# Two stacked blocks in float32, weights split in high and low parts: the order of the matmuls inside a wide tile, a wide first attention projection, and the place of two squares

### Which function is being tuned?

```python
def swa_sink_attention(h, w_qkv, q_gain, k_gain, sinks, w_o):
    qkv = h @ w_qkv                      # 256 x 1024 @ 1024 x 1536
    q, k, v = ...                        # 16 query heads, 4 key heads, 64 wide
    q = rmsnorm(q, q_gain)
    k = rmsnorm(k, k_gain)
    scores = einsum(q, band(k)) * scale + alibi, masked to a window of 128
    p = softmax([scores, sink])[..., :-1]
    return einsum(p, band(v)) @ w_o

def swiglu_ffn(h, w_gate_up, w_down):    # 1024 -> 2 x 2816 -> 1024
    g, u = split(h @ w_gate_up)
    return (silu(g) * u) @ w_down

# second_block: w_in has seven outputs of 1024, then two branches, w_out,
# and m = square(relu(u @ w_mlp_up)) @ w_mlp_down, 1024 -> 4096 -> 1024,
# with rms_norm ahead of and behind the mixer and the feed-forward
```

### What was edited?

`blocks` takes wide tiles one block at a time: high, low, high, low. The twelve tiles of the first attention's projection (`qkv`, 96 blocks) turn from narrow to wide; ScalarE gets twelve more copies (`spill_head`) and VectorE twelve more sums (`sum_head`), and a new semaphore `headed` tells of the scaled tile. In the stage `out2` ScalarE squares tile 6 ahead of the rounding of the next weights, and for the norm `mpre` it squares tiles 6 and 7 straight from PSUM, ahead of their copies.

```diff
-for _name in ("bx", "up0", "dn0", "up1", ...
+for _name in ("bx", "up0", "dn0", "qkv", "up1", ...
...
         def q_bank(t):
-            return bank[t if t < 4 else 2 + t % 2][:, 0:TOK]
+            return bank[t if t < 4 else 2 + t % 2][:, 0:2 * TOK]
...
             def blocks(slot, X, tiles, dst, first, last, at=0):
                 narrow = dst[:, 0:TOK]
-                for i0 in range(0, len(tiles), 2):
-                    pair = [(i, tiles[i]) for i in range(i0, min(i0 + 2, len(tiles)))]
+                step = 1 if dst.shape[1] == 2 * TOK else 2
+                for i0 in range(0, len(tiles), step):
+                    pair = [(i, tiles[i]) for i in range(i0, min(i0 + step, len(tiles)))]
...
+            def spill_head(t):
+                act.wait_ge(piece_done, 4 * B0["qkv"] + t + 1)
+                act.activation(spill[:, t % 4, :], q_bank(t)[:, TOK:2 * TOK], ACT.Copy).then_inc(spilled, 1)
...
-            def scale_head(t):
-                dve.wait_ge(piece_done, 4 * B0["qkv"] + t + 1)
-                dve.tensor_tensor(qkv[:, t, :], q_bank(t), rbc[:], ALU.mult).then_inc(emptied, 1)
+            def sum_head(t):
+                dve.wait_ge(spilled, S0["qkv"] + t + 1)
+                dve.tensor_tensor(qkv[:, t, :], q_bank(t)[:, 0:TOK], spill[:, t % 4, :], ALU.add)\
+                   .then_inc(emptied, 1)
+            def scale_head(t, summed=False):
+                if not summed:
+                    sum_head(t)
+                if t == 0:
+                    rms(NORM["mix1"])
+                dve.wait_ge(emptied, T0["qkv"] + t + 1)
+                dve.tensor_tensor(qkv[:, t, :], qkv[:, t, :], rbc[:], ALU.mult).then_inc(headed, 1)
...
                 if t < 7:
                     spill_tile(n, t % 4)
-                    next_weights(n)
-                if t < 7:
+                    if t < 6:
+                        next_weights(n)
                     act.wait_ge(emptied, T0["out2"] + t + 1)
                     square(t, NORM["post2"], mix[:, t, :])
+                    if t == 6:
+                        next_weights(n)
...
+            for t in (6, 7):
+                act.wait_ge(split_lo, SPLIT["mpre"] + t + 1)
+                square(t, NORM["mpre"], new_x(t))
+            keep_x(6)
+            keep_x(7)
```

More of the change, by code:

```diff
@@ L63 @@
 _s = 0
-for _name in ("bx", "up0", "dn0", "up1", "dn1", "x2", "q2", "k2", "g2", "ga", "gl", "ba", "out2",
+for _name in ("bx", "up0", "dn0", "qkv", "up1", "dn1", "x2", "q2", "k2", "g2", "ga", "gl", "ba", "out2",
               "mup"):
@@ L276, in build @@
         projected = sem("projected")
+        headed = sem("headed")
         xn_ready = sem("xn_ready")
@@ L704, in turn_values @@
             def turn_values():
-                pe.wait_ge(emptied, T0["qkv"] + 4)
+                pe.wait_ge(headed, 4)
                 for f in range(2):
@@ L715, in scores1 @@
                     pe.wait_ge(masked, i)
-                pe.wait_ge(emptied, T0["qkv"] + 4 + i + 1)
+                pe.wait_ge(headed, 4 + i + 1)
                 for cols, q_cols, k_cols in ((slice(0, P), slice(0, P), slice(0, P)),
@@ L1183, in head_square @@
                 j = t if t < 2 else t - 2
-                act.wait_ge(emptied, T0["qkv"] + t + 1)
+                act.wait_ge(headed, t + 1)
                 if j >= 2:
@@ L1201, in _ @@
                     rms(NORM["mix1"])
[L1202 to L1206, removed]
+                if t == 0 or t > 3:
+                    spill_head(t)
                 if t == 4:
@@ L1213, in _ @@
                         act.activation(kinv[:, j, :], lnk[:, j, :], ACT.Exp, scale=-0.5).then_inc(head_inv, 1)
+                    head_square(4)
+                if t == 5:
+                    head_rstd(0)
+                next_weights(4 * B0["qkv"] + t)
+                if t < 3:
+                    spill_head(t + 1)
+                if t in (0, 1, 5):
+                    head_square(t)
             def exps1(i):
@@ L1243, in _ @@
             for s in range(PAIRS1 + 1):
+                if s < 6:
+                    spill_head(s + 6)
                 if s >= 1:
@@ L1420, in _ @@
             pre_hi(1)
-            for t in (0, 2, 4, 6):
+            for t in (0, 2, 4):
                 keep_x(t)
@@ L1424, in _ @@
                 square_x(t)
-                if t < 6:
-                    pre_hi(t + 2)
+                pre_hi(t + 2)
                 square_x(t + 1)
-                if t < 6:
-                    pre_hi(t + 3)
+                pre_hi(t + 3)
+            for t in (6, 7):
[3 more added lines that the diff above has]
+            keep_x(7)
             def up_hi(tile, slot):
@@ L1727, in _ @@
             gated_down("dn0", "mix1", SPLIT["mix1"])
-            def scale_head(t):
-                dve.wait_ge(piece_done, 4 * B0["qkv"] + t + 1)
-                dve.tensor_tensor(qkv[:, t, :], q_bank(t), rbc[:], ALU.mult).then_inc(emptied, 1)
-            rms(NORM["mix1"])
-            for t in range(5):
-                scale_head(t)
+            def sum_head(t):
[9 more added lines that the diff above has]
+                dve.tensor_tensor(qkv[:, t, :], qkv[:, t, :], rbc[:], ALU.mult).then_inc(headed, 1)
+            for t in range(4):
+                if t == 1:
+                    sum_head(1)
+                    sum_head(2)
+                scale_head(t, t in (1, 2))
                 next_weights(4 * B0["qkv"] + t)
+            scale_head(4)
             for j in range(2):
@@ L1742, in _ @@
                                          op0=ALU.mult, op1=ALU.mult).then_inc(k_ready, 1)
+            next_weights(4 * B0["qkv"] + 4)
             scale_head(5)
@@ L2163, in fourth_piece @@
                 pool.wait_ge(piece_done, n - 3)
+                pool.wait_ge(hi_ready, n)
                 hi, lo = [w[:, 3, :, :].rearrange("p k m -> p (k m)") for w in (whi, wlo)]
@@ L2167, in fourth_piece @@
                 pool.wait_ge(hi_ready, n + 1)
+                pool.wait_ge(lo_ready, n)
                 pool.tensor_tensor(lo, src, hi.bitcast(F32), ALU.subtract).then_inc(lo_ready, 1)
```

### What did one profiled run look like?

One profiled execution on the slowest core, in us unless ns is written; L12 is line 12 of the kernel. 1 busy time (PEld: TensorE's weight loads), 2 busy tenths in 40 slices (PEclk: granted clock), 3 DMA queues, 4 the chain that ended last, 5 costly groups with the idle time before them and its releaser, 6 DMA issues.

```text
span 995.1 us, 18569 instructions
## 1 busy us (share of the span) xinstructions
PE 987.5 (99%) x6084; PEld 874.8 (88%) x6084; DVE 745.2 (75%) x1154; ACT 627.2 (63%) x1158; POOL 275.1 (28%) x257
## 2 busy tenths in 40 slices
PE   9999999999999999999999999999999999999998
PEld 7899888888999898888898888988889988888886
DVE  6997787776766778778766799987877768775443
ACT  7555666665556767666655578968485578774342
POOL 2441223321212222322212136642031445441000
PEclk9999999999999999999999999999999999999999
DMA  9784555555553335455555454554444536555531
GB/s 328 252 301 178 185 190 202 175 194 185 176 178 128 109 127 206 174 201 179 190 165 201 175 202 169 199 182 169 169 150 160 201 128 211 181 198 189 193 127 42
DMA packets 37707, 180.85 MB, mean 182 GB/s; under 512 B 3472, under 2 KB 7824, under 8 KB 19984
## 3 DMA queue, kind: packets, MB, share of 16 engines
q1 hardware_dynamic: 37504, 179.99, 51.6%
q10 hardware_dynamic: 144, 0.08, 0.0%
HBM read 179.01 MB, written 1.05 MB: 181 GB/s over the span
## 4 chain that ended last, share of the span: by engine, by line
PE 96%; ACT 1%; DVE 1%; issue 0%; POOL 0%; DMA 0%; SPq 0%; POOLq 0%; ACTq 0%
PE bank L491 42%; PE bank L497 26%; PE bank L493 6%; PE bank L495 6%; PE bank L533 4%; PE bank L534 4%; PE bank L535 4%; PE bank L614 1%; PE bank L738 1%; PE bank L722 1%; PE bank L752 0%; PE bank L621 0%; DMA raw<-in_stream 0%; PE bank L963 0%; PE bank L513 0%
## 5 line engine op out<-in xcount | busy, mean ns | idle before, releaser
L491 PE MATMUL bank<-xa,whi 128*128 128x512 f32 x1368 | 438.4, 396 | 0.7 <-DVE xa L1970 0.5
L1491 DVE TENSOR_TENSOR wlo<-raw,whi 128x1024 fp32r<-128x1024 f32 (+1 forms) x289 | 356.5, 1233 | 65.1 <-ACT whi L996 62.4
L996 ACT ACTIVATE whi<-raw 128x1024 fp32r<-128x1024 f32 (+2 forms) x289 | 301.2, 1042 | 53.1 <-PE bank L497 47.0
L497 PEld LDWEIGHTS bank<-xa,wlo 128*128 128x128 f32 x1536 | 284.5, 188 | 52.3
L497 PE MATMUL bank<-xa,wlo 128*128 128x256 f32 x1536 | 321.2, 279 | 0.0
L491 PEld LDWEIGHTS bank<-xa,whi 128*128 128x128 f32 x1368 | 215.1, 189 | 10.5 <-issue 1.1
L1027 ACT ACTIVATE spill<-bank 128x256 f32<-128x256 f32 x215 | 82.1, 382 | 170.8 <-PE bank L497 170.5
L1527 DVE TENSOR_TENSOR z<-bank,spill 128x256 f32<-128x256 f32 x184 | 77.6, 422 | 64.2 <-ACT spill L1027 63.4
L2062 POOL TENSOR_TENSOR gate<-act,rbc 128x256 f32<-128x256 f32 x44 | 64.1, 1457 | 169.2 <-ACT act L1156 164.0
L497 PE MATMUL bank<-xb,wlo 128*128 128x256 f32 x416 | 89.6, 281 | 0.0
L1499 DVE TENSOR_TENSOR wlo<-raw,whi 128x1024 fp32r<-128x1024 f32 x40 | 49.2, 1231 | 43.1 <-ACT whi L1005 43.0
(11 more groups left out here) (231 smaller groups left out, 1465.5 us busy)
## 6 DMA issues: line engine op xcount, KB each, us to landing
raw<-in_stream SPq DMA_DIRECT2D x137, 1024.0 KB, 4.7
raw<-in_stream SPq DMA_DIRECT2D x42, 512.0 KB, 4.9
raw<-in_stream SPq DMA_DIRECT2D x8, 768.0 KB, 4.3
bias<-in_bias SPq DMA_DIRECT2D x1, 3072.0 KB, 12.6
raw<-in_stream SPq DMA_DIRECT2D x8, 256.0 KB, 5.8
x<-in_x SPq DMA_DIRECT2D x4, 256.0 KB, 5.7
out<-x SPq DMA_DIRECT2D x3, 256.0 KB, 2.2
cons<-in_cons SPq DMA_DIRECT2D x1, 576.0 KB, 8.8
```

The lines of the kernel that those rows point to most:

```text
L491: pe.matmul(dst, whi[:, slot, at + i, :], X[:, k, :, :], start=first and i == 0, stop=False)
L497: ins = pe.matmul(narrow, wlo[:, slot, at + i, :], X[:, k, 0, :], start=False, stop=last and i == len(tiles) - 1)
L996: act.activation(whi[:, p, 0:kts, :].rearrange("p k m -> p (k m)"), src, ACT.Copy)\
L1491: dve.tensor_tensor(wlo[:, p, 0:kts, :].rearrange("p k m -> p (k m)"), src, whi[:, p, 0:kts, :].rearrange("p k m -> p (k m)").bitcast(F32) ...
```

### How long did it take before?

| | |
|---|---|
| median of 3 runs | 996.95 us (996.58 to 997.07) |
| profiled execution, time | 996.99 us |
| profiled execution, span | 995.1 us |
| TensorE matmul busy | 987.5 us, 99% |
| VectorE busy | 745.2 us, 75% |
| ScalarE busy | 627.2 us, 63% |
| chain that ended last, TensorE's share | 96% |
| wide high matmuls (512 columns, line 491) | 1368 + 256 + 192 = 1816 |
| TensorE granted clock, 290 to 390 us | 1.00 |
| busy 310 to 320 us (first attention), VectorE and ScalarE | 7.50 and 6.20 us |
| busy 330 to 340 us, VectorE and ScalarE | 7.02 and 8.38 us |
| TensorE idle before the norm sums (line 513), all of it | 0.8 us |

### What was expected?

TensorE was taken to bound the kernel, so time follows the distance between matmul starts. The terms 8.4 - 0.6 + 0.5 - 0.4 = +7.9 us gave 1004.8 us, range 1001.5 to 1008 us.

### What happened to the run time?

The edit cost 0.56% of the run time.

The changed kernel took 1002.51 us, the median of 4 runs (1002.27 to 1002.72), against 996.86 us (996.58 to 997.07) before. The ratio is 1.0056, with a 95% interval of 1.0044 to 1.0069: slower by 5.65 us, inside the forecast range and on the forecast side.

What follows compares the result with a forecast made beforehand.

Steps and rivals of the forecast that it cites:

- rejected alternative: If one-bank runs got the 346.9 ns of the last up projection's first tiles: 2.3 us saved, about 994.2 us; held unlikely.
- The order costs 5.2 ns a block: In 1624 wide blocks, high, low in turn instead of pairs was to lengthen the distance between matmul starts: +8.4 us.
- The wide attention projection: First attention's projection: 96 blocks go from 360 ns as narrow pairs to 353.8 ns as wide blocks, giving back 0.6 us.
- new waits: First attention's projection: added copies and sums fit ScalarE and VectorE, but the keys' norm gets a longer chain: +0.5 us.
- The sooner squares: Ahead of the norm sums: squares free at most TensorE's idle time, 0.8 us in all; counted as -0.4 us.

### Why was the prediction right, and where its terms were off?

TensorE is busy for 99% of the span, and its matmuls follow each other with hardly a wait; so the kernel's time is the number of matmuls times the distance between their starts. The forecast was 1004.8 us (1001.5 to 1008) against 996.95; the measured medians are 1002.51 and 996.86 us. The main cause of the 5.65 us is the order of the matmuls in a wide tile: with it alone put back to pairs (high, high, low, low), the changed kernel took 994.80 us, 7.7 us less. The forecast rested on four terms and one rejected alternative.

**The order costs 5.2 ns a block, 8.4 us on 1624 blocks: the cause right, the size slightly large.** It was read from the kernel before, where a gate and up stage has both orders behind one another, 353.8 ns alternating and 348.3 ns in pairs. These two differ by 5.5 ns, which would have made 8.9 us; the forecast took 5.2 ns without a reason, and over longer stretches it is 5.0 ns (353.3 against 348.3). In the changed kernel 60 blocks of that stage took 353.3 ns each, the stage 113.06 us in place of 111.47 us, and the stretches that had been paired added 7.6 us together, or 7.9 us without the one that came out fast. The granted clock was 1.00 in both kernels.

The Trainium skill, page "TensorE: Matmul & The Clock Gate", section "Back-to-back issue gap", gives N/2.4 + 2.5 ns as the gap of an isolated matmul of N columns at the full clock; an estimate from it is 215.8 and 109.2 ns for 512 and 256 columns, 325 ns a block in either order. For a stream of weight loads and matmuls the same section gives about 131 ns at 512 columns. The traces agree with neither figure: the pairs took 348.3 ns a block, and eight matmuls in a row, each with a weight load, settled at 226 to 227 ns for 512 columns and at 120 ns for 256. The measurement decides.

**Blocks that go to different banks were held to be the reason for a faster alternation (346.9 ns), and its reach to the long stages was called unlikely: the named reason was wrong.** In the first tiles of the last up projection the same unchanged code with the same banks ran at 346.9 ns before and at 353.1 ns after, and a stage that stays in one bank for each tile ran at 346.6 ns for 50 blocks in the changed kernel. The alternation has two steady patterns: in the fast one a high matmul starts 112 to 118 ns behind a low one and a low one 230 to 233 ns behind a high one (346.7 ns a block), in the slow one the distances repeat as 118, 241, 120, 236, 113, 232 ns (1060 ns for three blocks, 353.3 each). In every trace a stretch without a pause kept its pattern to its end. The kernel before with nothing but the new order gave profiled executions of 998.12, 1000.24 and 1004.05 us, with about 960, 700 and 90 blocks in the fast pattern, and each gate and up stage at 110.93 or 113.06 us. The changed kernel had its long stages in the slow one in the one execution that was profiled, and its four times lie within 0.5 us; so the 5.65 us are what its executions fell into, not the least that this order can take.

That the slow distance came for nearly all blocks, as the forecast assumed, was in part luck: the execution of 998.12 us was only 1.9 us slower than the kernel before it ran beside (996.25 us). The rejected alternative was real as a mechanism, but not seen in full: all 1624 blocks at 346.7 ns would have saved 2.6 us, yet the two down stages and the six projections of the second block, 608 of these blocks, ran slowly in all four traces with the new order, and none of the ten executions with the new order was faster than the kernel before. An estimate for the changed kernel with every other long stage fast (the start of the program, both gate and up stages and the last up projection, 1047 blocks x 6.6 ns) is 1002.5 - 6.9 = 995.6 us, a little below the kernel before and above the 994.80 us of the pairs; no such execution was measured.

**The wide attention projection gives 0.6 us and costs 0.5 us of new waits: the gain right, the waits mis-sized.** Its blocks went from 360 to 353.3 ns. The projection and what follows it became 0.41 us shorter in the changed kernel, where the forecast counted 0.1 us, and the list of TensorE's waits names none for the added copies or sums. ScalarE and VectorE took them into idle time: from 290 to 340 us they were busy 37.59 and 39.19 us of 50.

**The sooner squares bring 0.4 us: less than half of what they brought.** The stretch from the norm behind the second mixer to the first tiles of the last up projection became 0.95 us shorter, although 32 of its blocks fell into the slow pattern. I had bounded this by the reported idle time, 0.8 us, and halved it. But the distance from the last block to the norm's sum shrank from 835 to 121 ns in one norm and from 500 to 116 ns in the other, 1.10 us together. The listed idle time, 0.56 and 0.22 us, begins only where the matmul before has ended, 0.28 us after its start; in a stream the next one starts after some 120 ns already, so each pause costs about 0.16 us more than is listed. In the first of the two norms 0.2 us came back as a new short pause ahead of the next sums. In the kernel with pairs the wide projection and the squares together gave some 1.4 us in the stretches that they touch.

The sum shows where the 2.3 us between forecast and result lie: the order 0.8 us less (8.4 against 7.6, about half of it from the stretch that fell into the fast pattern), the norms 0.55 us better, the attention 0.3 us better, 0.1 us in the start of the program, and some 0.4 us behind the last matmul and in the spread of the runs.

What decides the pattern of a stage is not shown. In these traces it changed only where TensorE started again after a pause or after matmuls of another kind, and in some stages it differed between executions of one program, while others were slow every time. No run here tried to force it. Nor is it shown why the distances depend on the sequence of widths at all.

### What carries over to other kernels?

When an engine has no idle time left, look at the distance between the starts of its instructions, and look for stretches of the old trace where the new order already runs; here they gave the right sign and 8.4 us for an order that cost 7.6 us. If such stretches show two prices for the same order, take it that both can occur, and give the cheap one a chance that matches. An order whose distance was the same in every trace (pairs: 111.47 us a stage) is the safer choice against one that is 0.5% faster or 1.4% slower by stage and execution. And before you fear more copies and sums, see whether the engines that get them have idle time in that stage.

### What did the runs show of the hardware that was not expected?

- One stream of alternating 512- and 256-column matmuls, each with its own weights, runs at 346.7 or at 353.3 ns for a couple, in the same program, at the same granted clock (1.00), and holds that speed over 300 and more blocks.
- The distances depend on the neighbours: 512 columns settle at 226 to 227 ns and 256 columns at 120 ns in rows of eight, after some five matmuls of 228 to 236 ns. So groups of eight (349.1 ns a block) were slower than pairs (348.3 ns), and pairs slower than the lucky alternation (346.7 ns).
- The same instructions taken as high, low, low, high ran as the pairs did: 994.80 us both.
